# Three groups of rounded matmul inputs begin 64, 64 and 128, and 256 bytes further in their partitions than the weight tiles they are multiplied with

## The chip, the core and the metric

The kernel runs on one core of a Trainium2 chip. The metric is the device time of one execution in microseconds; a time "before" is the median of three executions, and a profile is one further execution recorded by the hardware profiler. SBUF is the on-chip memory of 128 partitions; an address below is a place in bytes within each partition. TensorE (PE in the rows) multiplies; VectorE (DVE), ScalarE (ACT) and GpSimd (POOL) compute element by element; SyncE (SP) issues most of the loads.

## What is computed

Two models, one after the other, on x of 256 tokens by 1024 features in float32, batch one.

```
first block, layer 0: h = rmsnorm(x); proj = h @ rec_w_in          # 1024 x 4624
                      LRU branch and SSD branch; x = x + mixed @ rec_w_out
                      x = x + (silu(g) * u) @ ffn_w_down           # g, u = split(rmsnorm(x) @ ffn_w_gate_up), hidden 2816
first block, layer 1: q, k, v = rmsnorm(x) @ att_w_qkv; three dilated windows; x = x + o @ att_w_out
                      the same feed-forward with its own weights
second block, twice:  h = norm(x) * (1 + scale) + shift; p = h @ w_in   # into 18 pieces
                      MLA branch, RWKV-7 branch, gated linear attention branch
                      merged = sum of sigmoid(gate) * branch; x = x + gate * norm(merged @ w_out)
```

## The kernel before

Features lie along partitions, tokens along the free dimension. A weight matrix comes in units of 1024 x 128 (eight tiles of 128 x 128), and a matmul multiplies one tile of 128 x 128 (the stationary operand, which a separate weight load brings in) with 128 x 256 moving elements. Most products are split in three: the weights are rounded to float32r (`high`) and the rest is kept (`low`), and so is the input. For each of the eight tiles three matmuls add into one bank: high weights with high input, high weights with low input, low weights with high input. A unit is therefore 24 matmuls.

`multiply_unit` (L669) does this for a unit of a `Stream`, from L705, or from L694 for jobs in which the input is the stationary operand and the weights move (`by_token`); the first two units of some jobs go through L664 in pieces, two tiles at a time. The feed-forward has its own loop: `ffn_pe` (L1488) multiplies through `three_passes` (L1478), whose three matmuls are L1483, L1484 and L1485. Its up stage goes in halves of 48 matmuls (two column groups of 128, eight tiles, three passes; 22 halves a layer, the first from L1498), its down stage in eight outputs of two parts of 33 matmuls.

The splitting runs beside it. For a unit, ScalarE (L719) or VectorE (L714) writes the high part and VectorE (L730) the low part. For the feed-forward ScalarE writes the high half (L2382, down L2414) and VectorE the low (L2302, down L2310), each into a slot which the matmuls before have let go.

All these tiles are views of one arena, placed by hand. `aligned` (L206) puts a rounded tile at a multiple of 16 floats (64 bytes) from the arena's start. Counted from there, modulo 512 bytes, the length of one partition of a weight tile, the parts begin at:

| operand | input high, low | weights high, low | used by |
|---|---|---|---|
| `HX` (L334) | 0, 0 | 0, 0 | first projections of the recurrent layer, 36 units; of the second block, 68 units in each of two layers |
| `H_PARTS` (L309) | 0, 0 | 0, 0 | feed-forward up, 44 units' worth in each layer; q, k, v of attention, 24 units |
| `HIDDEN_PARTS` (L311) | 0, 0 | 0, 0 | feed-forward down, 528 matmuls (22 units' worth) in each layer |
| `CQ_HIGH`, `CQ_LOW`, `CKV_HIGH`, `CKV_LOW` | 64, 64 | 0, 0 | MLA jobs `uqn`, `uqr`, `ukn`, `ukv` (the last by token) |
| `R_HIGH`, `R_LOW` | 192, 192 | 0, 0 | `ro` |
| `OG_HIGH`, `OG_LOW` | 192, 64 | 0, 0 | `go` |
| `M_HIGH`, `M_LOW` | 64, 0 | 0, 0 | `out` |
| `DIRECT_HIGH`, `DIRECT_LOW` | 256, 256 | 128, 0 | `rec_ob` |

Tile steps are 512 bytes in the weights and 1024 bytes in the input, so a row of the table holds for all tiles of a job. Two jobs (`dt`, `gl`) load only 16 weight columns. The remaining products (`rec_oa`, `att_out`, `mo`, `gb`, `r`, `v` and others) are in plain float32 with unsplit operands.

Of the kernel before, what the change touches and what calls it, by code (L numbers as in the profile page):

```python
# [26 lines left out]
T = 256  # L27
TT = T // P
D = 1024
DK = D // P  # L30
COLS = 256
# [132 lines left out]
def program(nc, A, out, stop=None):  # L164
    with ExitStack() as ctx:
# [5 lines left out]
        def flat(x):  # L171
            return x.rearrange("p a b -> p (a b)")
# [3 lines left out]
        COMMON = CONST.shape[1] + PACKS * P + 2 * DK * T + 6 * T + 4 + 56  # L176
# [4 lines left out]

        KD_ = FFN // P
        UNIT, RAWS, HIGHS = DK * P, 5, 3
        WHOLE = 2 * KD_ * COLS + 2 * 2 * T
        SPLIT_AT, SPLIT = COMMON + WHOLE, 2 * 2 * DK * COLS + 2 * DK * T + 2 * KD_ * T
        psum = [ctx.enter_context(nc.psum_tensor(f"bank{i}", [P, 512], F32))[:, :] for i in range(8)]
        place, views_made = [0], [0]

        def buf(*shape):
            n = int(np.prod(shape))  # L190
            at = place[0]
            place[0] += n
            assert place[0] <= AR, ("the arena is too small", place[0])
            v = common[:, at:at + n] if at < COMMON else arena[:, at - COMMON:at - COMMON + n]
            if len(shape) == 2:
                v = v.rearrange("p (a b) -> p a b", a=shape[0])
            if len(shape) == 3:
                v = v.rearrange("p (a b c) -> p a b c", a=shape[0], b=shape[1])
            return v

        def shaped(v, shape):
            if len(shape) == 2:
                return v.rearrange("p (a b) -> p a b", a=shape[0])
            return v

        def aligned():  # L206

            place[0] += (COMMON - place[0]) % 16
            return place[0]

        def rounded(*shape, at=None):

            n = int(np.prod(shape))
            if at is None:
                at = aligned()
                place[0] += n
            assert COMMON <= at and at + n <= AR, ("the arena is too small", at)
            views_made[0] += 1
            with ExitStack() as room:
                if at > COMMON:  # L220
                    room.enter_context(nc.sbuf_tensor(f"below_{views_made[0]}", [P, at - COMMON], F32))
                v = room.enter_context(nc.sbuf_tensor(f"rounded_{views_made[0]}", [P, n], F32R))
            return shaped(v[:, :], shape)
# [10 lines left out]
        def in_place(*shape):  # L234

            v = rounded(*shape, at=aligned())
            return buf(*shape), v
# [24 lines left out]

        with nc.sbuf_tensor("whole", [P, WHOLE], F32) as whole, nc.sbuf_tensor("parts", [P, SPLIT], F32R) as parts:
            pass


        first_base = base + WHOLE
        place[0] = base + WHOLE

# [29 lines left out]
        WHOLE_AT, WHOLE_N = UNIT + UNIT // 2, KD_ * P  # L299
# [4 lines left out]
        slot_floats = DK * COLS  # L304
# [1 line left out]

        UP_W = [[x.rearrange("p (k c) -> p k c", k=DK) for x in pair] for pair in part_slots]
        DOWN_W = [[x[:, 0:KD_ // 2 * P].rearrange("p (k c) -> p k c", c=P) for x in pair] for pair in part_slots]
        H_PARTS = [parts[:, (4 + e) * slot_floats:(5 + e) * slot_floats].rearrange("p (k t) -> p k t", t=T) for e in range(2)]  # L309
        hidden_at = 6 * slot_floats  # L310
        HIDDEN_PARTS = [parts[:, hidden_at + e * KD_ * T:hidden_at + (e + 1) * KD_ * T].rearrange("p (k t) -> p k t", t=T) for e in range(2)]  # L311
        place[0] = first_base
        Q, K, SQA, RS = (buf(DK, T) for _ in range(4))
        assert place[0] == SPLIT_AT + 4 * slot_floats
        place[0] += 2 * DK * T
        VT, O, SQK = buf(TT, D), buf(DK, T), buf(DK, T)
        ROT = O
        SC, PR, PT = ([buf(CAUSAL) for _ in range(n)] for n in (2, 4, 4))
# [9 lines left out]


        place[0] = base  # L330
        assert WHOLE_AT + 2 * WHOLE_N <= HIGHS * UNIT + 2 * DK * T
        lent = place[0]
        UNIT_HIGH = [rounded(UNIT) for _ in range(HIGHS)]
        HX = [rounded(DK, T) for _ in range(2)]  # L334
        UNIT_RAW, UNIT_LOW = zip(*[in_place(UNIT) for _ in range(RAWS)])
        assert place[0] == base + WHOLE
        M, M_LOW = in_place(DK, T)
# [71 lines left out]
        BDT, KDT, VTK, KKT = ([buf(D), None] for _ in range(4))  # L409
        after_tokens = place[0]  # L410
        AN[0], TURNED[0], GN[0] = (buf(16, CH) for _ in range(3))
        assert place[0] <= lent + HIGHS * UNIT + 2 * DK * T
        place[0] = after_tokens
        place[0] += D
        VTK[1], KKT[1], KDT[1] = flat(V_)[:, 0:D], buf(D), flat(V_)[:, D:2 * D]
        BDT[1] = AN[1].rearrange("p h c -> p (h c)")

# [461 lines left out]
        def gained_high_act(k, gain):  # L879

            act.activation(H_PARTS[0][:, k, :], X[:, k, :], ACT.Copy, scale=gain(k))\
               .then_inc(first_high.sem, 1)

        def gained_low_v(ks, gain):

            for k in ks:
                dve.wait_ge(first_high.sem, first_high.due(dve))
                dve.scalar_tensor_tensor(H_PARTS[1][:, k, :], X[:, k, :], gain(k), H_PARTS[0][:, k, :].bitcast(F32), ALU.mult, ALU.subtract)\
                   .then_inc(first_split.sem, 1)
# [27 lines left out]
        def shift_act(l):  # L917

            for k in range(DK):
                act.wait_ge(scaled.sem, scaled.due(act))  # L920
                act.activation(HX[0][:, k, :], H[:, k, :], ACT.Identity, bias=MODS[l][:, k:k + 1])\
                   .then_inc(layer_high.sem, 1)
# [74 lines left out]
        def unit_columns(w, lo, c=P, k=0):  # L997
            v = w.rearrange("(k p) n -> p k n", p=P)
            return lambda i, slot: [(slot[:, :, 0:c], v[:, k:k + DK, lo + i * P:lo + i * P + c])]
# [4 lines left out]

        def first_proj(w, n, lo, high, rhs=HX):
            return Stream(n, 2 * n, rhs, unit_columns(w, lo), high=high)

        rec_xb0, rec_xb1 = first_proj(w_in, 1, 3 * D, "vector"), first_proj(w_in, 5, 3 * D + COLS, "scalar")
        rec_x = first_proj(w_in, 4, 0, "scalar")
        rec_dt = Stream(2, 1, HX, unit_columns(w_in, 4608, 16), high="vector", width=16)  # L1010
        rec_gate = first_proj(w_in, 4, D, "vector")
        rec_za, rec_zb = first_proj(w_in, 1, 2 * D, "vector"), first_proj(w_in, 3, 2 * D + COLS, "scalar")
        rec_oa = Stream(4, 8, MIX[:, 0:DK], unit_columns(A["rec_w_out"][0], 0))
        rec_ob = Stream(4, 8, (DIRECT_HIGH, DIRECT_LOW), unit_columns(A["rec_w_out"][0], 0, P, DK), high="scalar", highs=OUT_HIGHS)
        att_q, att_k = (first_proj(w_qkv, 4, n * D, "scalar", H_PARTS) for n in range(2))
        att_v = [Stream(2, 4, H_PARTS, token_columns(w_qkv, 2 * D + n * 512), kt=4, width=COLS, high="scalar", by_token=True) for n in range(2)]
        att_out = Stream(4, 8, O, unit_columns(A["att_w_out"][0], 0))
# [17 lines left out]
        def second_jobs(l):  # L1035
# [9 lines left out]
            def proj(name, n, high=None, at=0):  # L1045
                return Stream(n, 2 * n, HX if high else H, columns(w, IN_AT[name] + at * COLS), high=high)

# [11 lines left out]
            def head_loads(v, kt, heads, lo, c):  # L1059
# [5 lines left out]
                "cq": proj("cq", 2, "vector"), "ckv": proj("ckv", 1, "vector"),  # L1065
                "kr": Stream(1, 1, HX, kr_loads, high="vector", per=2),
                "wl": Stream(1, 1, HX, columns(w, IN_AT["wl"]), high="vector"),
                "gl": Stream(1, 1, HX, columns(w, IN_AT["gl"], 16), high="vector", width=16),
# [419 lines left out]
        def ffn_pe(l, sums, summed):  # L1488
# [4 lines left out]
            for k in range(0, DK, 2):  # L1493
                pe.wait_ge(first_split.sem, first_split.due(pe, 2))
                for m in range(2):
                    for a, b in ((0, 0), (0, 1), (1, 0)):
                        for kk in (k, k + 1):
                            last = pe.matmul(psum[0][:, m * T:m * T + T], UP_W[0][a][:, kk, m * P:m * P + P], H_PARTS[b][:, kk, :],  # L1498
                                             start=(m, kk, a, b) == (0, 0, 0, 0), stop=kk == DK - 1 and a == 1, skip_group_check=True)
# [6 lines left out]
            def up_half(s, j):  # L1506
                pe.wait_ge(lo_ready[s].sem, j + (turns + 1))
                for m in range(2):
                    last = three_passes(psum[s][:, m * T:m * T + T], UP_W[s], slice(m * P, m * P + P), DK, H_PARTS, True, True)
                last.then_inc(product[s].sem, 1)  # L1510
# [7 lines left out]
            with pe.Fori(0, DK // 2) as j:  # L1518
                for q in range(2):
                    pe.wait_ge(hidden_ready.sem, UPS * l + (UPS + 1) // 2)  # L1520
                    pe.wait_ge(evicted[q].sem, j + down)
                    pe.wait_ge(lo_ready[0].sem, j * 2 + (turns + UPS + q + 1))
                    three_passes(psum[q][:, 0:T], DOWN_W[0], slice(0, P), UPS, [x[:, 0:UPS] for x in HIDDEN_PARTS], True, False)\
                        .then_inc(first_part_used.sem, 1)
                    pe.wait_ge(hidden_ready.sem, UPS * (l + 1))
                    pe.wait_ge(lo_ready[1].sem, j * 2 + (turns + UPS + q + 1))
                    three_passes(psum[q][:, 0:T], DOWN_W[1], slice(0, P), UPS, [x[:, UPS:] for x in HIDDEN_PARTS], False, True)\
                        .then_inc(product[q].sem, 1)
# [776 lines left out]
        def ffn_v(l):  # L2305
# [7 lines left out]
            def up_turn(j, more):  # L2313
# [5 lines left out]
                else:  # L2319
# [8 lines left out]
                dve.wait_ge(vector_step.sem, vector_step.due(dve))  # L2328
                dve.tensor_copy(two(HIDDEN_PARTS[0], j), hidden)\
                   .then_inc(hidden_hi_ready.sem, 1)  # L2330
                dve.wait_ge(hidden_hi_ready.sem, j + (UPS * l + 1))
                dve.tensor_tensor(two(HIDDEN_PARTS[1], j), hidden, two(HIDDEN_PARTS[0], j).bitcast(F32), ALU.subtract)\
                   .then_inc(hidden_ready.sem, 1)
# [1505 lines left out]
```

## Time and profile before

| | |
|---|---|
| median of three executions | 1972.92 us (1972.18 to 1974.24) |
| profiled execution, first to last instruction | 1965.3 us |
| TensorE busy | 1887.5 us, 96% |
| VectorE busy | 1340.6 us, 68% |
| ScalarE busy | 746.8 us, 38% |
| mean DMA rate | 149 GB/s |

The profiled execution is given by its span alone; the median lies 7.6 us above it. Consecutive matmuls overlap in the record, each being shown for 283 ns from its start although the next starts long before, so the time that one costs is not its duration: it is the step from one start to the next. The timeline gives a run of matmuls as its start, its length and its count, and the step is the length less the last one's duration, divided by the count less one.

### The profile page before, as it was taken

To read this page: it belongs to the slowest core of one execution; us is meant where nothing else is said; L and a number is where in the kernel's file an instruction comes from. 1 tells how busy PE (TensorE), PEld (TensorE's weight loads), DVE (VectorE), ACT (ScalarE), POOL (GpSimd) and SP (SyncE) were. 2 spreads that over 40 slices of the span, in tenths; PEclk is the share of its full clock that TensorE was granted. 3 is DMA by queue.
4 is the path that set the end of the run, shared out by engine and by line. 5 is a ranking of instruction groups with operands and counts; after the bars stand their busy time and mean duration, and the time that the engine had idled before them with its cause. 6 is when DMAs were issued, how large, how long until landed. Compare 5 with 4: busy or idle time off the path is not lost.

```text
span 1965.3 us, 42020 instructions
## 1 busy us (share of the span) xinstructions
PE 1887.5 (96%) x18191; PEld 1755.6 (89%) x18191; DVE 1340.6 (68%) x1755; ACT 746.8 (38%) x1099; POOL 89.0 (5%) x131
## 2 busy tenths in 40 slices
PE   7999999999899999999999999998999999999999
PEld 7987999998699999998887799997998887889988
DVE  8897688657648866864676459666764766458755
ACT  5573433444533332222234333254223233325154
POOL 2000000000400000001000000000002000000000
PEclk9999999999999999999999999999999999999999
DMA  8554477964347785653540145554662542035644
GB/s 221 140 151 150 143 250 252 272 185 129 98 134 255 246 255 129 163 161 99 148 129 25 46 119 163 140 151 118 162 179 81 151 132 62 25 98 162 166 116 138
DMA packets 473225, 291.90 MB, mean 149 GB/s; under 512 B 26775, under 2 KB 467580, under 8 KB 472872
## 3 DMA queue, kind: packets, MB, share of 16 engines
q1 hardware_dynamic: 466720, 262.13, 47.6%
q0 software_dynamic: 5312, 25.32, 3.4%
q10 hardware_dynamic: 1032, 2.11, 0.4%
q8 instruction: 124, 2.03, 0.4%
q14 instruction: 37, 0.30, 0.1%
HBM read 287.95 MB, written 1.05 MB: 147 GB/s over the span
## 4 chain that ended last, share of the span: by engine, by line
PE 83%; DVE 11%; ACT 3%; issue 2%; DMA 1%; POOL 0%; DVEq 0%; ACTq 0%
PE bank L705 40%; PE bank L1483 6%; PE bank L1485 6%; PE bank L1484 6%; PE bank L694 3%; DVE rounded L730 3%; PE bank L664 3%; PE bank L946 3%; PE bank L1689 1%; PE bank L1676 1%; PE bank L1113 1%; ACT rounded L719 1%; PE bank L938 1%; PE bank L1657 1%; DVE rounded L714 1%
## 5 line engine op out<-in xcount | busy, mean ns | idle before, releaser
L705 PE MATMUL bank<-rounded 128*128 128x256 f32 (+1 forms) x5160 | 631.4, 283 | 9.7 <-DVE rounded L730 7.4
L705 PEld LDWEIGHTS bank<-rounded 128*128 128x128 f32 (+1 forms) x5160 | 617.8, 189 | 18.6 <-DVE rounded L730 10.5
L730 DVE TENSOR_TENSOR rounded<-arena,rounded 128x1024 fp32r<-128x1024 f32 (+1 forms) x275 | 332.0, 1214 | 78.0 <-ACT rounded L719 70.8
L1483 PE MATMUL bank<-parts 128*128 128x256 f32 x1024 | 290.3, 283 | 1.0 <-DVE parts L2310 1.0
L1484 PE MATMUL bank<-parts 128*128 128x256 f32 x1024 | 289.8, 283 | 0.0
L1485 PE MATMUL bank<-parts 128*128 128x256 f32 x1024 | 289.8, 283 | 0.0
L770 ACT ACTIVATE arena<-bank 128x512 f32<-128x512 f32 x114 | 67.7, 597 | 357.3 <-PE bank L705 344.3
L705 PE MATMUL bank<-common,arena 128*128 128x256 f32 x896 | 199.4, 380 | 0.0
L1483 PEld LDWEIGHTS bank<-parts 128*128 128x128 f32 x1024 | 196.6, 192 | 1.4 <-issue 1.3
L1484 PEld LDWEIGHTS bank<-parts 128*128 128x128 f32 x1024 | 196.6, 192 | 0.1
L1485 PEld LDWEIGHTS bank<-parts 128*128 128x128 f32 x1024 | 196.6, 192 | 0.0
L719 ACT ACTIVATE rounded<-arena 128x1024 fp32r<-128x1024 f32 x144 | 150.5, 1055 | 116.5 <-PE bank L705 75.8
L705 PEld LDWEIGHTS bank<-common,arena 128*128 128x128 f32 x896 | 168.2, 189 | 26.8 <-issue 2.3
L714 DVE CAST rounded<-arena 128x1024 fp32r<-128x1024 f32 (+1 forms) x131 | 89.2, 681 | 72.9 <-PE bank L705 47.1
L2382 ACT ACTIVATE parts<-whole 128x2048 fp32r<-128x2048 f32 x44 | 84.2, 1916 | 131.0 <-PE bank L1485 103.9
L2302 DVE TENSOR_TENSOR parts<-whole,parts 128x2048 fp32r<-128x2048 f32 x44 | 100.7, 2292 | 20.1 <-ACT parts L2382 19.4
L705 PE MATMUL bank<-arena 128*128 128x256 f32 x416 | 91.1, 379 | 0.0
L946 PE MATMUL bank<-common,arena 128*128 128x128 f32 x519 | 78.1, 285 | 12.2 <-DMA common<-in_const 6.8
L705 PEld LDWEIGHTS bank<-arena 128*128 128x128 f32 x416 | 78.9, 190 | 11.5 <-issue 1.0
L2310 DVE TENSOR_TENSOR parts<-whole,parts 128x1408 fp32r<-128x1408 f32 x32 | 52.0, 1625 | 39.5 <-ACT parts L2414 39.5
L946 PEld LDWEIGHTS bank<-common,arena 128*128 128x128 f32 x519 | 58.6, 145 | 22.0 <-DMA common<-in_const 6.8
L2414 ACT ACTIVATE parts<-whole 128x1408 fp32r<-128x1408 f32 x32 | 44.1, 1379 | 69.6 <-PE bank L1485 60.7
(409 smaller groups left out, 2402.6 us busy)
## 6 DMA issues: line engine op xcount, KB each, us to landing
arena<-in_w_in SPq DMA_DIRECT2D x190, 512.0 KB, 3.8
whole<-in_ffn_w_gate_up SPq DMA_DIRECT2D x44, 1024.0 KB, 5.2
arena<-in_ada_w POOLq DMA_DIRECT2D x32, 768.0 KB, 6.4
whole<-in_ffn_w_down SPq DMA_DIRECT2D x16, 1408.0 KB, 7.2
arena<-in_rec_w_in SPq DMA_DIRECT2D x36, 512.0 KB, 3.8
arena<-in_att_w_qkv SPq DMA_DIRECT2D x24, 512.0 KB, 3.9
arena<-in_rec_w_out SPq DMA_DIRECT2D x16, 512.0 KB, 3.8
arena<-in_mla_w_o SPq DMA_DIRECT2D x16, 512.0 KB, 3.9
```

The source lines that it names most:

```text
L664: last = pe.matmul(psum[s][:, i * T:i * T + T], w[a][:, kk, :], job.rhs[b][:, kk, :], start=(i, kk, a, b) == (0, 0, 0, 0), stop=kk == job. ...
L705: last = pe.matmul(psum[s][0:c, m % 2 * T:m % 2 * T + T], w[a][:, k, cols], x[b][:, k, :], start=(k, a, b) == (0, 0, 0), stop=k == job.kt ...
L714: write(high_view(job_of[u], u), raw_view(job_of[u], u, UNIT_RAW)).then_inc(done.sem, 1)
L719: high_parts(act, lambda to, frm: act.activation(to, frm, ACT.Copy), high_by_act[0].pop(0), unit_high_s)
L730: dve.tensor_tensor(raw_view(job_of[u], u, UNIT_LOW), raw, high_view(job_of[u], u).bitcast(F32), ALU.subtract)\
L770: return lambda i, bank, done, rounds: act.activation(two(dst, i, lo), bank, func).then_inc(done, 1)
L946: last = pe.transpose(bank[:, n * P:n * P + P], x, ident)
L1483: pe.matmul(bank, w_hi, x_hi, start=start and k == 0, stop=False)
L1484: pe.matmul(bank, w_hi, x_lo, start=False, stop=False)
L1485: last = pe.matmul(bank, w_lo, x_hi, start=False, stop=stop and k == n - 1)
L2302: dve.tensor_tensor(UP_W[s][1], WHOLE_UP[s], UP_W[s][0].bitcast(F32), ALU.subtract)\
L2382: act.activation(UP_W[s][0], WHOLE_UP[s], ACT.Copy)\
```

## The change

The arena grows by 128 floats (512 bytes) for the `whole` part and by 256 floats for the `parts`, and three groups of inputs begin a little further: `HX` by 16 floats for both parts, `H_PARTS` by 16 floats (high) and 32 floats (low), `HIDDEN_PARTS` by 64 floats for both parts (and 128 floats of room). Weight tiles, and all else that moves, move by whole multiples of 128 floats (512 bytes). No instruction is added or taken away.

```diff
-        WHOLE = 2 * KD_ * COLS + 2 * 2 * T
-        SPLIT_AT, SPLIT = COMMON + WHOLE, 2 * 2 * DK * COLS + 2 * DK * T + 2 * KD_ * T
+        LINE = 128
+        X_SHIFT, H_SHIFT, HIDDEN_SHIFT = (16, 16), (16, 32), (64, 64)
+        WHOLE = 2 * KD_ * COLS + 2 * 2 * T + LINE
+        SPLIT_AT, SPLIT = COMMON + WHOLE, 2 * 2 * DK * COLS + 2 * DK * T + 2 * KD_ * T + 2 * LINE
...
-        H_PARTS = [parts[:, (4 + e) * slot_floats:(5 + e) * slot_floats].rearrange("p (k t) -> p k t", t=T) for e in range(2)]
-        hidden_at = 6 * slot_floats
-        HIDDEN_PARTS = [parts[:, hidden_at + e * KD_ * T:hidden_at + (e + 1) * KD_ * T].rearrange("p (k t) -> p k t", t=T) for e in range(2)]
+        h_at = 4 * slot_floats
+        H_PARTS = [parts[:, h_at + H_SHIFT[e] + e * slot_floats:h_at + H_SHIFT[e] + (e + 1) * slot_floats].rearrange("p (k t) -> p k t", t=T) for e in range(2)]
+        hidden_at = 6 * slot_floats + LINE
+        HIDDEN_PARTS = [parts[:, hidden_at + HIDDEN_SHIFT[e] + e * KD_ * T:hidden_at + HIDDEN_SHIFT[e] + (e + 1) * KD_ * T].rearrange("p (k t) -> p k t", t=T) for e in range(2)]
...
-        HX = [rounded(DK, T) for _ in range(2)]
+        x_room = rounded(2 * DK * T + LINE)
+        HX = [shaped(x_room[:, X_SHIFT[e] + e * DK * T:X_SHIFT[e] + (e + 1) * DK * T], (DK, T)) for e in range(2)]
```

The other lines of the diff make the same room in the places that share this memory.

## Rows read from the trace of the kernel before

**Rows 1.** The page: span, TensorE's share, its granted clock, and the chain.

```profile
span 1965.3 us, 42020 instructions
...
PE 1887.5 (96%) x18191; PEld 1755.6 (89%) x18191; DVE 1340.6 (68%) x1755; ACT 746.8 (38%) x1099; POOL 89.0 (5%) x131
...
PEclk9999999999999999999999999999999999999999
...
PE 83%; DVE 11%; ACT 3%; issue 2%; DMA 1%; POOL 0%; DVEq 0%; ACTq 0%
PE bank L705 40%; PE bank L1483 6%; PE bank L1485 6%; PE bank L1484 6%; PE bank L694 3%; DVE rounded L730 3%; PE bank L664 3%; PE bank L946 3%; PE bank L1689 1%; PE bank L1676 1%; PE bank L1113 1%; ACT rounded L719 1%; PE bank L938 1%; PE bank L1657 1%; DVE rounded L714 1%
```

**Rows 2.** Groups by line and form, TensorE: count, busy us, mean ns, idle before.

```profile
L705 PE MATMUL bank<-rounded 128*128 128x256 f32 x5088 | 623.2, 283 | 9.7 <-DVE rounded L730 7.4 <-ACT arena L770 1.6 <-ACT common L3260 0.6
L1483 PE MATMUL bank<-parts 128*128 128x256 f32 x1024 | 290.3, 283 | 1.0 <-DVE parts L2310 1.0
...
L705 PE MATMUL bank<-common,arena 128*128 128x256 f32 x896 | 199.4, 380 | 0.0
L705 PE MATMUL bank<-arena 128*128 128x256 f32 x416 | 91.1, 379 | 0.0
```

**Rows 3.** Inputs at 0: timeline of an HX run; one feed-forward line, 230 to 330.

```profile
27.82 48.40 PE L705 MATMUL bank<-rounded 128*128 128x256 f32 x402
```

```profile
L1484 PE MATMUL bank<-parts x279: 283/283/283, 229.8 to 329.8; 128*128 128x256 f32 x140
```

**Rows 4.** Inputs at 0 but 16 weight columns (`dt`): timeline, and its weight loads.

```profile
76.18 2.78 PE L705 MATMUL bank<-rounded 128*128 128x256 f32 x23
```

```profile
L705 PEld LDWEIGHTS bank<-rounded x22: 94/94/94, 76.4 to 78.8; 128*16 128x16 f32 x22
```

**Rows 5.** Both inputs at 64: timeline of `uqn` with `uqr`, `ukn`'s second unit, `ukv`.

```profile
846.10 17.12 PE L705 MATMUL bank<-rounded 128*128 128x256 f32 x144
```

```profile
866.77 2.55 PE L705 MATMUL bank<-rounded 128*128 128x256 f32 x21
```

```profile
871.23 2.28 PE L694 MATMUL bank<-rounded 128*128 128x256 f32 x18
```

**Rows 6.** Both inputs at 192: timeline of `ro`, before and after a stall.

```profile
1196.79 10.48 PE L705 MATMUL bank<-rounded 128*128 128x256 f32 x91
```

```profile
1212.06 5.70 PE L705 MATMUL bank<-rounded 128*128 128x256 f32 x47
```

**Rows 7.** Mixed inputs: `go` (192, 64), `out` (64, 0), `rec_ob` in pieces and by units.

```profile
1314.26 15.95 PE L705 MATMUL bank<-rounded 128*128 128x256 f32 x134
```

```profile
1337.78 13.96 PE L705 MATMUL bank<-rounded 128*128 128x256 f32 x116
```

```profile
198.01 3.16 PE L664 MATMUL bank<-rounded 128*128 128x256 f32 x25
```

```profile
201.12 5.13 PE L705 MATMUL bank<-rounded 128*128 128x256 f32 x42
```

**Rows 8.** Feed-forward up: timelines of ScalarE and VectorE.

```profile
303.33 1.92 ACT L2382 ACTIVATE parts<-whole 128x2048 fp32r<-128x2048 f32 x1 [3.32 <-PE bank L1485]
309.09 1.92 ACT L2382 ACTIVATE parts<-whole 128x2048 fp32r<-128x2048 f32 x1 [3.84 <-PE bank L1485]
```

```profile
305.92 2.29 DVE L2302 TENSOR_TENSOR parts<-whole,parts 128x2048 fp32r<-128x2048 f32 x1
```

**Rows 9.** Feed-forward down: timelines of ScalarE and VectorE.

```profile
377.85 1.38 ACT L2414 ACTIVATE parts<-whole 128x1408 fp32r<-128x1408 f32 x1 [2.64 <-PE bank L1485]
381.75 1.38 ACT L2414 ACTIVATE parts<-whole 128x1408 fp32r<-128x1408 f32 x1 [2.52 <-PE bank L1485]
```

```profile
379.64 1.62 DVE L2310 TENSOR_TENSOR parts<-whole,parts 128x1408 fp32r<-128x1408 f32 x1
```

**Rows 10.** Stretches: busy us by engine, granted clock, DMA share, GB/s.

```profile
24.00:76.00 52.00, 51.51 (x429) 51.30 (x429) 48.44 (x83) 31.57 (x44) 0.00 (x0) 1.00 0.66 179
...
222.00:355.00 133.00, 132.51 (x1101) 132.22 (x1101) 101.31 (x90) 52.86 (x41) 5.30 (x10) 1.00 0.68 225
355.00:413.00 58.00, 58.00 (x486) 58.00 (x485) 38.47 (x35) 24.31 (x25) 7.05 (x8) 1.00 0.95 276
```

More of the change, by code:

```diff
@@ L314, in program @@
         assert place[0] == SPLIT_AT + 4 * slot_floats
-        place[0] += 2 * DK * T
+        place[0] += 2 * DK * T + LINE
         VT, O, SQK = buf(TT, D), buf(DK, T), buf(DK, T)
@@ L330, in program @@
         place[0] = base
-        assert WHOLE_AT + 2 * WHOLE_N <= HIGHS * UNIT + 2 * DK * T
+        assert WHOLE_AT + 2 * WHOLE_N <= HIGHS * UNIT + 2 * DK * T + LINE
         lent = place[0]
         UNIT_HIGH = [rounded(UNIT) for _ in range(HIGHS)]
-        HX = [rounded(DK, T) for _ in range(2)]
+        x_room = rounded(2 * DK * T + LINE)
+        HX = [shaped(x_room[:, X_SHIFT[e] + e * DK * T:X_SHIFT[e] + (e + 1) * DK * T], (DK, T)) for e in range(2)]
         UNIT_RAW, UNIT_LOW = zip(*[in_place(UNIT) for _ in range(RAWS)])
@@ L411, in program @@
         AN[0], TURNED[0], GN[0] = (buf(16, CH) for _ in range(3))
-        assert place[0] <= lent + HIGHS * UNIT + 2 * DK * T
+        assert place[0] <= lent + HIGHS * UNIT + 2 * DK * T + LINE
         place[0] = after_tokens
-        place[0] += D
+        place[0] += D + LINE
         VTK[1], KKT[1], KDT[1] = flat(V_)[:, 0:D], buf(D), flat(V_)[:, D:2 * D]
```

## Prediction

> **What bounds the kernel now.** I read the page first: TensorE is busy for 96% of the span, and it holds 83% of the chain of work that ended last, with the three-pass line L705 alone at 40%, the feed-forward's three lines at 18%, L694 and L664 at 3% each [rows 1]. So a shorter step of the matmuls is worth nearly its whole time. Next the groups by line: 5088 split matmuls come from L705 and some 1024 from each feed-forward line; each is recorded for 283 ns [rows 2]. That is not what one costs. The cost is the step between starts, which only the timeline tells. An `HX` run has 402 matmuls in 48.40 us, (48.40 - 0.28) / 401 = 120.0 ns each; the feed-forward line L1484 starts 279 times from 229.8 to 329.8, 359.7 ns apart, and as it is one of three that is 119.9 [rows 3]. The granted clock in these stretches is 1.00, the 2.4 GHz level [rows 10], so the clock has nothing to give.
>
> **Is 120 ns the floor?** Two kinds of rows say no. `dt` has the same moving input and the same 256 columns, but loads 16 weight columns in place of 128: (2.78 - 0.28) / 22 = 113.6 ns [rows 4]. The matmul itself can go faster; something that comes with the full weight load holds it up. And the kernel contains the experiment already, since some inputs happen to begin elsewhere, relative to their weights, than at 0 modulo 512 bytes:
> - both at 64: (17.12 - 0.28) / 143 = 117.8 ns for 144 matmuls, (2.55 - 0.28) / 20 = 113.5 for the unit after a stall, and 117.6 for the job by token [rows 5];
> - both at 192: (10.48 - 0.28) / 90 = 113.3 for 91 matmuls, and 117.8 after a stall in the same job with the same places [rows 6];
> - mixed: `go` 117.8, `out` (13.96 - 0.28) / 115 = 119.0, `rec_ob` 120.0 in pieces and 118.3 by units [rows 7].
>
> The same line, shape and clock thus has steps of 113.3 to 120.0 ns, and the places differ. What I read from it: while one matmul streams its input, the next one's weights are read; when both begin alike they get in each other's way, always by 6.7 ns; when they don't, by 4.5 ns or by nothing. Which of the last two holds changes at a stall, so it depends on how the two reads fall in time, not on the place alone, and I can't tell in advance which a run will lock into.
>
> The Trainium skill speaks against this change. "TensorE: Matmul & The Clock Gate", section "Step-by-step: what each phase is for", says that TensorE has two independent read ports and that loading the next tile's weights takes nothing from the running matmul's reads; by that rule the places would not matter and the time would stay at 1972.9. The trace disagrees: 120.0 against 113.3 and 117.8 in the rows above.
>
> **The change part by part.** Nothing is issued more or less, so there is only the step of the matmuls whose inputs move. Everything else that moves does so by multiples of 512 bytes, and the relation to its weights, modulo 512, stays; I cost it at nothing. So does writing the inputs 64 bytes further: the CQ and R tiles are written by the same engines at such places now. A unit of 24 matmuls takes 2.88 us at 120.0, 2.827 at 117.8 and 2.72 at 113.3: savings of 0.053 or 0.160 us.
> - `HX`, both 64 further: 36 + 2 x 68 = 172 units. Nearest are the jobs with one common shift [rows 5, 6]. A layer has about 292 matmuls of these near 117.8 and 137 near 113.3, 68% and 32%; by that mix a unit saves 0.68 x 0.053 + 0.32 x 0.160 = 0.087 us, together 15.0 us. Not all counts: between the units TensorE waits now and then for the split (7.4 us of idle before L705 [rows 2]) and a faster run ends in a longer wait. L705's share of the chain is 40% of 1965.3 = 786 us; its matmuls are 5088 at 120 ns and 1312 plain ones, 611 us and 290 us, 901 us in all [rows 1, 2]. So 87% lies on the path: 13.1 us. Bounds: 172 x 0.053 x 0.87 = 7.9 and 172 x 0.160 x 0.87 = 23.9 us.
> - `H_PARTS`, 64 and 128: 2 x 44 units' worth of up and 24 of attention. The passes now differ in shift, as in `go`, `out` and `rec_ob` [rows 7]; nearest is `go`, whose high part is shifted for two passes of three and whose low part by another amount, 117.8: 88 x 0.053 = 4.7 us in the up stage, where matmuls run without a gap and all of it counts, and 24 x 0.053 x 0.87 = 1.1 in attention. Bounds: by `rec_ob` in pieces nothing; by the fastest rows (88 + 24 x 0.87) x 0.160 = 17.4 us.
> - `HIDDEN_PARTS`, both 256: 44 units' worth. No job has 256 with weights at 0 in all three passes, `rec_ob` has it in one. Bounds: nothing, if 256 bytes is as good as 0 again, and 44 x 0.160 = 7.0. I take the mix of the common shifts, 44 x 0.087 = 3.8 us.
>
> Does another engine become late? In the up stage a half takes 5.76 us; the split for the slot that it frees begins on ScalarE at 303.33 and leaves VectorE at 308.21, and the event that ends the next half shows at 309.09, 0.88 us later [rows 8]. At 113.3 a half takes 5.44, and 0.56 is left. In the down stage a part takes 3.90 between ScalarE's starts, and VectorE ends at 381.26, 0.49 before the next [rows 9]; at 113.3 a part takes 3.74, and 0.3 is left. There DMA is busy for 0.95 at 276 GB/s [rows 10]; 2% faster fits, the full 5.6% would just not, in 58 us of each layer, a loss of at most a microsecond.
>
> Sum: 13.1 + 4.7 + 1.1 + 3.8 = 22.7 us. The profiled span of 1965.3 would become 1942.6; with the 7.6 us by which the median stands above it, 1950.
>
> **The rivals.**
> - All three groups lock into the fast step, 113.3. For it: a long run without a stall keeps its state, and feed-forward loops have none for some 185 us. Against it: the long 64-byte run is at 117.8 [rows 5]. 23.9 + 17.4 + 7.0 = 48.3 us: 1925.
> - The small gains only: 64 always gives 117.8, the pair 64 and 128 behaves as `out`, 119.0 (24 ns a unit, (88 + 24 x 0.87) x 0.024 = 2.6 us), and 256 counts as 0. 7.9 + 2.6 = 10.5: 1962.
> - The change doesn't do what it says, since the places are not the cause: jobs at 117.8 and 113.3 differ from those at 120 in something else that I took for the place, or the two reads are independent, as the skill's sentence has it. For it: one and the same job shows two steps [rows 6]. Against it: the runs at 0, in two lines of code, both show 120.0 [rows 3], and none of the shifted ones by units does [rows 5 to 7]. 1973.
> - Slower: passes of unequal shift disturb one another. `rec_ob` loses its whole gain when the order of passes changes (120.0 against 118.3) and `out` pays 1.2 ns more than an equal shift of 64 [rows 5, 7]. If 64 and 128 cost as much above 120 as `go` lies below it, 2.2 ns, (88 + 24 x 0.87) x 24 x 2.2 = 5.8 us, and the other groups must give less than that, as they would if 64 and 256 gave nothing: 1979. It decides from a half of the up stage longer than 5.76 us.
>
> **How the numbers follow.** 0.50 for the forecast, 0.20 for the fast step throughout, 0.18 for the small gains, 0.07 for no effect and 0.05 for slower. A measurement of this kernel can tell about 0.2%, 4 us, from no change. The first three are faster by more than that: 0.88; same 0.07; slower 0.05. The range leaves out the last two and a little below the fast case: 1924 to 1966.
>
> **What would show it.** Timelines of an `HX` run, of a half of the up stage and of a down part: steps of 117.8 or 113.3 ns in place of 120.0 confirm the mechanism group by group; recorded durations of 276 or 281 ns in place of 283 go with them. The jobs whose places stay (`uqn`, `ro`, `go`, `out`) should keep their steps, but may lock otherwise. If the up stage's step is near 113.3, the prediction was too cautious by some 9 us there; if the down stage stays at 120.0, 256 bytes equals 0. If the steps shrink and the span doesn't, idle time before L705 put down to the split at L730 has grown. The forecast fails outright if `HX` runs stay at 120.0.

## The result, and the profile after

The changed kernel takes 1960.72 us (median of four executions, 1958.26 to 1965.46) against 1972.55 for the kernel before, 0.9946 of its time with an interval of 0.9932 to 0.9961: 11.8 us less, where 22.7 were forecast. A ratio here is an estimate from all executions and not the quotient of the two medians; by it the saving is 10.6 us. The profiled execution took 1960.96 us for a span of 1959.2.

The page of the changed kernel; under PE is its busy time, PEclk is the granted clock in tenths, and the last two lines are the chain of work that ended last. Lines of code stand four further down than before (L705 is L709 now, L1484 is L1488, L730 is L734).

```profile
span 1959.2 us, 42020 instructions
...
PE 1880.1 (96%) x18191; PEld 1745.0 (89%) x18191; DVE 1340.3 (68%) x1755; ACT 747.2 (38%) x1099; POOL 88.6 (5%) x131
...
PEclk9999999999999998999999999998999999999999
...
PE 79%; DVE 12%; ACT 4%; issue 2%; DMA 1%; POOL 0%; ACTq 0%; DVEq 0%; SPq 0%
PE bank L709 39%; PE bank L1488 6%; PE bank L1487 6%; PE bank L1489 5%; DVE rounded L734 3%; PE bank L698 3%; PE bank L668 3%; PE bank L950 2%; PE bank L1693 1%; PE bank L1680 1%; ACT rounded L723 1%; DVE rounded L718 1%; PE bank L1117 1%;
```

TensorE holds 79% of the chain in place of 83% [rows 1]; VectorE has 12 in place of 11, ScalarE 4 in place of 3. The other engines are busy for as long as before, and TensorE is busy for 7.4 us less.

Two `HX` runs, from the timeline (start, length, engine, line, count): the one that [rows 3] show before, and one in the second block.

```profile
28.82 45.39 PE L709 MATMUL bank<-rounded 128*128 128x256 f32 x384
```

```profile
797.82 10.36 PE L709 MATMUL bank<-rounded 128*128 128x256 f32 x90
```

The steps are (45.39 - 0.28) / 383 = 117.8 ns and (10.36 - 0.28) / 89 = 113.3 ns, where before all were 120.0. Both steps of the jobs that happened to lie aside [rows 5, 6] have come to `HX`. Taken from the single starts, in stretches of six steps, about 1032 of some 5970 split matmuls outside the feed-forward lie near 113.3 (252 before) and 4632 near 117.8 (1362 before).

The feed-forward line L1488, up stage and then down stage of a layer (count, recorded durations, first and last start):

```profile
L1488 PE MATMUL bank<-parts x283: 274/280/282, 230.0 to 329.7; 128*128 128x256 f32 x142
```

```profile
L1488 PE MATMUL bank<-parts x56: 283/283/283, 699.9 to 719.7; 128*128 128x256 f32 x56
```

Up: 99.7 / 282 / 3 = 117.8 ns, with recorded durations of 280. Down: 19.8 / 55 / 3 = 120.0, with 283. So 64 and 128 help as forecast, and 256 bytes does nothing.

The two profiled spans lie 6.1 us apart, the medians 11.8. The difference goes with TensorE's clock. In the profiled executions its mean is 0.994 before and 0.990 after. One stretch where they part, from the view by stretches (length, busy time of PE, PEld, DVE, ACT and POOL, granted clock, DMA share, GB/s), first before, then after:

```profile
143.00:149.50 6.50, 6.03 (x48) 5.28 (x46) 6.19 (x10) 3.79 (x3) 0.00 (x0) 1.00 0.46 137
149.50:156.50 7.00, 5.21 (x20) 3.71 (x20) 6.46 (x13) 1.49 (x2) 0.00 (x0) 1.00 0.00 0
```

```profile
143.00:149.50 6.50, 5.07 (x37) 3.93 (x35) 6.19 (x10) 3.51 (x3) 0.00 (x0) 1.00 0.29 85
149.50:156.50 7.00, 5.86 (x12) 4.02 (x13) 5.43 (x13) 1.49 (x2) 0.00 (x0) 0.51 0.00 0
```

The granted clock falls to 0.51, the 1.2 GHz level, in the execution in which the matmuls before had more gaps (TensorE was busy for 5.07 us of 6.50), and stays at 1.00, 2.4 GHz, in the other (6.03 of 6.50). The stages around have gaps in both kernels, and such stretches differ from execution to execution: of 50 executions of the kernel before, the ten with a mean clock of 0.993 took 1967.0 us on average, and the eight with 0.990 took 1972.3. A span of one execution is therefore good to some 5 us here, and medians are compared below.

### The profile page after: what moved, and what is told of

It is laid out like the page before. It is cut to its first block, busy times and chain, and to the rows that moved or that the text cites. A ratio compares the mean times of both kernels' runs of the same rounds, so it can differ in the third digit from the quotient of the medians.

```text
span 1959.2 us, 42020 instructions
## 1 busy us (share of the span) xinstructions
PE 1880.1 (96%) x18191; PEld 1745.0 (89%) x18191; DVE 1340.3 (68%) x1755; ACT 747.2 (38%) x1099; POOL 88.6 (5%) x131
## 3 DMA queue, kind: packets, MB, share of 16 engines
q10 hardware_dynamic: 1032, 2.11, 0.4%
## 4 chain that ended last, share of the span: by engine, by line
PE 79%; DVE 12%; ACT 4%; issue 2%; DMA 1%; POOL 0%; ACTq 0%; DVEq 0%; SPq 0%
PE bank L709 39%; PE bank L1488 6%; PE bank L1487 6%; PE bank L1489 5%; DVE rounded L734 3%; PE bank L698 3%; PE bank L668 3%; PE bank L950 2%; PE bank L1693 1%; PE bank L1680 1%; ACT rounded L723 1%; DVE rounded L718 1%; PE bank L1117 1%; PE bank L942 1%; PE bank L1661 1%
## 5 line engine op out<-in xcount | busy, mean ns | idle before, releaser
L709 PE MATMUL bank<-rounded 128*128 128x256 f32 (+1 forms) x5160 | 622.7, 281 | 11.0 <-DVE rounded L734 8.7
L709 PEld LDWEIGHTS bank<-rounded 128*128 128x128 f32 (+1 forms) x5160 | 607.8, 186 | 21.2 <-DVE rounded L734 12.8
L734 DVE TENSOR_TENSOR rounded<-arena,rounded 128x1024 fp32r<-128x1024 f32 (+1 forms) x275 | 331.9, 1214 | 76.8 <-ACT rounded L723 69.3
L1488 PE MATMUL bank<-parts 128*128 128x256 f32 x1024 | 287.7, 281 | 0.0
L709 PE MATMUL bank<-common,arena 128*128 128x256 f32 x896 | 199.4, 380 | 0.0
L1487 PEld LDWEIGHTS bank<-parts 128*128 128x128 f32 x1024 | 195.2, 191 | 2.8 <-issue 1.4
L1488 PEld LDWEIGHTS bank<-parts 128*128 128x128 f32 x1024 | 193.7, 189 | 0.1
L1489 PEld LDWEIGHTS bank<-parts 128*128 128x128 f32 x1024 | 193.2, 189 | 0.0
L709 PEld LDWEIGHTS bank<-common,arena 128*128 128x128 f32 x896 | 168.1, 189 | 26.9 <-issue 2.3
L709 PE MATMUL bank<-arena 128*128 128x256 f32 x416 | 93.0, 385 | 0.0
L709 PEld LDWEIGHTS bank<-arena 128*128 128x128 f32 x416 | 80.4, 194 | 12.6 <-issue 1.5
L950 PE MATMUL bank<-common,arena 128*128 128x128 f32 x519 | 78.3, 285 | 13.1 <-DMA common<-in_const 7.1
```

Of the source, the lines that this page charges most:

```text
L709: last = pe.matmul(psum[s][0:c, m % 2 * T:m % 2 * T + T], w[a][:, k, cols], x[b][:, k, :], start=(k, a, b) == (0, 0, 0), stop=k == job.kt ...
L734: dve.tensor_tensor(raw_view(job_of[u], u, UNIT_LOW), raw, high_view(job_of[u], u).bitcast(F32), ALU.subtract)\
L950: last = pe.transpose(bank[:, n * P:n * P + P], x, ident)
L1487: pe.matmul(bank, w_hi, x_hi, start=start and k == 0, stop=False)
L1488: pe.matmul(bank, w_hi, x_lo, start=False, stop=False)
L1489: last = pe.matmul(bank, w_lo, x_hi, start=False, stop=stop and k == n - 1)
```

## The experiments

**Steps alone.** A kernel of matmuls with the three passes of a unit on tiles that are written once; the inputs' distance is changed, with a run without a gap and one after a pause for each. In outline:

```
for k in range(8):
    for a, b in ((0, 0), (0, 1), (1, 0)):       # high, low
        matmul(bank, weights[a][:, k, :], inputs[b + shift][:, k, :])
```

> A kernel of its own, which computes nothing of the reference: it copies x to the output and multiplies one unit of rounded weights with one rounded input over and over, 24 matmuls a unit in the three passes, for 20 pairs of shifts of the high and the low input. For each pair one unit at 0, then without a gap four units at the shift, then a pause in which VectorE works, then three units at the shift. Theory A (what counts is the place of the input relative to the next weights modulo 256 bytes): 120.0 ns a matmul at shifts of 0, 256 and 512 bytes, 113.3 to 118 at all others, and the same shift may settle at either of 113.3 and 117.8, before and after the pause. Rival B (modulo 512 bytes, and the down stage of the feed-forward kept its 120.0 for another reason, such as its split or its loads): at 256 bytes 113.3 to 118, at 512 bytes 120.0. Rival C (the place is not the cause): all pairs alike.

The timeline of its runs without a gap, with the inputs 0, 64, 128, 192 and 256 bytes further than the weights:

```profile
25.78 7.48 PE L39 MATMUL bank<-tiles 128*128 128x256 f32 x61
...
98.82 7.35 PE L39 MATMUL bank<-tiles 128*128 128x256 f32 x61
...
122.72 8.47 PE L39 MATMUL bank<-tiles 128*128 128x256 f32 x70
...
147.77 8.44 PE L39 MATMUL bank<-tiles 128*128 128x256 f32 x73
...
172.80 6.40 PE L39 MATMUL bank<-tiles 128*128 128x256 f32 x52
```

The steps are 120.0, 117.8, 118.7, 113.3 and 120.0 ns. 320 gave 117.7, 384 118.7, 448 113.3 and 512 again 120.0: the pattern repeats after 256 bytes, not 512. That alone takes `HIDDEN_PARTS` out of the sum. Mixed pairs (high, low): 64 with 128 gave 117.7 and 128 with 64 118.9; 192 with 64 gave 117.8 and 64 with 0 118.9, as the jobs with these places had, `go` with 117.8 and `out` with 119.0 [rows 7]. Every run after a pause agreed with the one without a gap but for 0 with 64 (117.8, then 120.1), so that 64 seemed to be 117.8 for good and 192 to be 113.3. That was wrong, as the run on restarts below shows.

**The groups one by one.** Each is the changed kernel with one group's shift left and the others taken back.

```diff
-        X_SHIFT, H_SHIFT, HIDDEN_SHIFT = (16, 16), (16, 32), (64, 64)
+        X_SHIFT, H_SHIFT, HIDDEN_SHIFT = (0, 0), (0, 0), (64, 64)      # HIDDEN only
+        X_SHIFT, H_SHIFT, HIDDEN_SHIFT = (16, 16), (0, 0), (0, 0)      # HX only
+        X_SHIFT, H_SHIFT, HIDDEN_SHIFT = (0, 0), (16, 32), (0, 0)      # H only
```

`HIDDEN_PARTS` alone:

> Only the down stage's input is shifted, by 256 bytes. Theory A: no gain, ratio 0.999 to 1.001, the down stage's step stays at 120.0 ns. Rival B: the stage gains when the rest of the kernel is left alone, up to 7 us, ratio down to 0.9965.

1970.34 against 1968.63 us, 1.0011 (1.0002 to 1.002): no gain, if anything 2 us more. Its down stage, line L1488:

```profile
L1488 PE MATMUL bank<-parts x56: 282/284/284, 700.0 to 719.8; 128*128 128x256 f32 x56
```

19.8 / 55 / 3 = 120.0 ns, as before.

`HX` alone:

> Only HX is shifted, by 64 bytes in both parts. If the gain is that of the matmuls alone, some 8 us by the stages of the two traces: ratio about 0.996. If the whole of the change's 12 us came from elsewhere (H_PARTS, or a difference between executions), less than 4 us, above 0.998.

1961.57 against 1968.63 us, 0.9967 (0.9954 to 0.9981): 7.1 us less (3.7 to 9.1). From the single starts the split matmuls outside the feed-forward step by 117.3 ns on average, by 119.1 in the kernel before: 1.8 x 5800 = 10.4 us of steps saved (720 matmuls near 113.3, 4458 near 117.8). A third of it doesn't come out of the time, going by the medians.

`H_PARTS` alone:

> Only H_PARTS is shifted, by 64 and 128 bytes. By the stages of the two traces 4 us in the two up stages and 1 to 1.5 in attention: ratio about 0.997. With e3 the two should add up to the change's 0.9946; if they don't, something joins them, or the executions scatter by that much.

1964.57 against 1968.63 us, 0.9984 (0.9975 to 0.9993): 4.1 us less by the medians, 3.1 by the ratio. The up stage of the first layer:

```profile
L1488 PE MATMUL bank<-parts x283: 275/281/282, 229.9 to 329.7; 128*128 128x256 f32 x142
```

99.8 / 282 / 3 = 118.0 with its one stall, 117.8 from the single starts. The three runs sum to 7.1 + 4.1 - 1.7 = 9.5 us, and the change took 11.8; the intervals of the four (each 2 to 3 us either way) cover that.

**Other places, and weights that move.** The kernel of matmuls again, with inputs at places about 192 and with weights set aside.

> The kernel of e1 with other places, now two pauses of different length for each, and the weights shifted too. It computes nothing of the reference. First the inputs at 0, 144, 160, 176, 192, 208, 224, 240 and 248 bytes with weights at 0, then inputs, weights (high, high) 0 and 64; 0 and 192; 64 and 64; 192 and 192; 0 and 256; 64 and 128; then inputs at 192 with the low weights at 64; inputs 192, 128; 128, 192; 224, 192. Theory (only input less weights modulo 256 counts): weights at 64 act as inputs at 192, 113.3 ns; weights at 192 as inputs at 64, 117.8; equal shifts of both and 256 as 0, 120.0; inputs at 64 with weights at 128 as 192, 113.3. Rival (the inputs' own place counts, as they are the ones shifted in the kernel): 64 and 64 at 117.8, 0 and 64 at 120.0. For the places around 192 I expect a band at 113.3 some 32 to 64 bytes wide.

About 192 there is no band: 144 gave 118.7, 160 117.4 to 118.8, 176 119.3, 208 119.1, 224 118.3, 240 117.1 and 248 120.0, and 192 itself 113.3 in all three runs; it is a sharp place. Weights and inputs both at 64, both at 192, and weights at 256 with inputs at 0 gave 120.0: what counts is the distance between the two, modulo 256, as the prediction read it (with 512 for 256). But weights at 64 with inputs at 0, a distance of 192, gave 117.8 where 113.3 was expected, inputs at 64 with weights at 128, the same distance, gave 113.3, and weights at 192 with inputs at 0, a distance of 64, gave 113.3 without a gap and 117.8 after a pause. So the distance doesn't fix which of the two steps a run gets.

**All at 192, and one at a time.**

```diff
-        X_SHIFT, H_SHIFT, HIDDEN_SHIFT = (16, 16), (16, 32), (64, 64)
+        X_SHIFT, H_SHIFT, HIDDEN_SHIFT = (48, 48), (48, 48), (48, 48)  # all
+        X_SHIFT, H_SHIFT, HIDDEN_SHIFT = (16, 16), (16, 32), (48, 48)  # HIDDEN
+        X_SHIFT, H_SHIFT, HIDDEN_SHIFT = (48, 48), (16, 32), (64, 64)  # HX
```

All three:

> All three groups are shifted by 192 bytes in both parts. If the step there is 113.3 ns as in e1, a unit saves 0.160 us: the up stages 14 us, the down stages up to 7, attention 3, HX up to 24, together some 45 us, ratio 0.977. Rival: a faster TensorE runs into the split (its slack in the down stage was 0.49 us before, 0.3 then) and into the loads; then the down stage gives 0 to 3 us and the HX jobs end in longer waits, together 25 to 30 us, ratio 0.986. If a pause makes HX fall back to 117.8, as in one job of before, HX gives no more than at 64: ratio 0.985.

1944.05 against 1972.02 us, 0.9857 (0.9842 to 0.9872): faster than the kernel before and than the change. It isn't the 0.977 that 113.3 ns throughout would have brought. Its first `HX` run and a part of its layer 1 down stage:

```profile
28.72 45.51 PE L709 MATMUL bank<-rounded 128*128 128x256 f32 x385
```

```profile
L1488 PE MATMUL bank<-parts x57: 281/281/281, 714.9 to 734.7; 128*128 128x256 f32 x57
```

Both have 117.8 ns, though the distance is 192. The up stage, which the expectation had at 113.3, is the same; in layer 1 it has one stall in this stretch and steps of 117.8 on either side:

```profile
L1488 PE MATMUL bank<-parts x283: 281/281/287, 579.8 to 679.9; 128*128 128x256 f32 x142
```

So the shortfall stands in the steps first: from the single starts the up stage gains about 5.5 us in the two layers, not 14. About 2680 of its 5940 split matmuls outside the feed-forward are near 113.3.

`HIDDEN_PARTS` at 192:

> The changed kernel, with HIDDEN_PARTS shifted by 192 bytes in place of 256. Theory A: the down stage's step falls from 120.0 to 113.3 ns, 1056 x 6.7 = 7.0 us less, ratio to before about 0.991. If the split or the loads bound the stage at once, its step falls all the same but stalls between parts take it back: 0.994 as for the change.

1955.19 against 1972.02 us, 0.9921 (0.9907 to 0.9934). Down stage:

```profile
L1488 PE MATMUL bank<-parts x57: 281/281/281, 714.9 to 734.7; 128*128 128x256 f32 x57
```

117.9 ns in place of 120.0: the group whose move had done nothing now gains, and the ratio falls by 0.0025 (intervals 0.0013 to 0.0015 either way). From the single starts the two layers' down stages step by 116.0 and 117.6 ns on average, 3.4 us on 2 x 528 matmuls; 0.0025 of 1970 is 4.9. Theory A had 113.3 throughout, 7.0 us: the runs at 117.8 keep half of it back.

`HX` at 192:

> The change with HX at 192, 192 in place of 64, 64; the other two groups as in the change (H_PARTS 64 and 128, HIDDEN_PARTS 256). All three groups at 192 took 0.9857 of the time before and the change with HIDDEN_PARTS alone at 192 took 0.9921. If the distance between these, 12.6 us, is HX's, this run gives 0.9946 less 0.0064 = 0.988, 1949 us, with HX steps mostly at 113.3 outside of the long first run. If it is H_PARTS' (64 and 128 to 192, 192: 88 units at up to 0.106 us, at most 9.3 us), HX at 192 is worth as much as at 64 and this run gives 0.994, 1960 us.

1954.04 against 1968.45 us, 0.9914 (0.9895 to 0.9933), between the two expectations. The same first run as above:

```profile
28.82 45.38 PE L709 MATMUL bank<-rounded 128*128 128x256 f32 x399
```

(45.38 - 0.28) / 398 = 113.3 ns, in the same stage and at the same distance at which the kernel with all three at 192 had 117.8. On average the split matmuls step by 115.4 ns, 1.6 less than in the changed kernel, some 9 us over 5770 of them; 0.9946 - 0.9914 of 1970 us is 6.3. Again some is missing, and the waits put down to the low split (`DVE rounded L734`) are 11.5 us here.

**What sets the step.** The kernel of matmuls at 64 and at 192, in 16 stretches each, with a pause of another length before each but the first; then both again while ScalarE copies tiles, and again while DMAs land. The edit, shortened:

```diff
-                units(4, banks[1], high, low).then_inc(paused, 1)
+                for i in range(16):            # shift 16 or 48 floats; pause of 512 + 53 i elements
+                    units(2, banks[1], shift).then_inc(paused, 1)
+                    pe.wait_ge(resumed, n)
```

> A kernel of matmuls alone that computes nothing of the reference: the three passes of a unit with both inputs at 64, then at 192, each in 16 stretches of two units (48 matmuls) with pauses of 16 different lengths between them; first with nothing beside it, then while ScalarE copies tiles of 128x2048 without end, then while DMAs of 1 MB land without end. It asks what makes a run lock into 113.3 or 117.8 ns. Theory A: the moment of the restart sets it, so that the step changes from stretch to stretch with the length of the pause, with nothing beside it already; by the jobs with one common shift in the kernel before about a third of the 96 stretches at 113.3 and two thirds at 117.8, alike for 64 and 192. Theory B: the place sets it (64 always 117.8 and 192 always 113.3 when nothing runs beside, as in the two kernels of matmuls before this one), and traffic of other engines or of DMAs throws a run out of it: the first 32 stretches are all alike within a place, and mixed ones stand in the sections with ScalarE or DMA. Theory C: neither changes it, 64 is 117.8 and 192 is 113.3 in all six sections; then what the kernel shows beside that comes from something that is not in this run.

The timeline at 64 with nothing beside, pauses growing downward (in brackets the idle time before a stretch):

```profile
31.84 5.92 PE L40 MATMUL bank<-tiles 128*128 128x256 f32 x48 [0.71 <-DVE scratch L67]
38.61 5.92 PE L40 MATMUL bank<-tiles 128*128 128x256 f32 x48 [0.85 <-DVE scratch L67]
45.42 5.71 PE L40 MATMUL bank<-tiles 128*128 128x256 f32 x48 [0.89 <-DVE scratch L67]
52.08 5.92 PE L40 MATMUL bank<-tiles 128*128 128x256 f32 x48 [0.95 <-DVE scratch L67]
59.00 5.92 PE L40 MATMUL bank<-tiles 128*128 128x256 f32 x48 [1.00 <-DVE scratch L67]
65.99 5.71 PE L40 MATMUL bank<-tiles 128*128 128x256 f32 x48 [1.06 <-DVE scratch L67]
```

And at 192:

```profile
154.17 5.73 PE L40 MATMUL bank<-tiles 128*128 128x256 f32 x48 [0.84 <-DVE scratch L67]
160.80 5.92 PE L40 MATMUL bank<-tiles 128*128 128x256 f32 x48 [0.89 <-DVE scratch L67]
167.67 5.73 PE L40 MATMUL bank<-tiles 128*128 128x256 f32 x48 [0.95 <-DVE scratch L67]
174.41 5.73 PE L40 MATMUL bank<-tiles 128*128 128x256 f32 x48 [1.00 <-DVE scratch L67]
181.19 5.92 PE L40 MATMUL bank<-tiles 128*128 128x256 f32 x48 [1.06 <-DVE scratch L67]
```

A stretch of 5.92 us has settled at 117.8 ns and one of 5.71 or 5.73 at 113.3 (the first steps after a pause are longer, so the row's own quotient is no step). Nothing differs between the stretches of one place but the pause: that part of theory A holds. Its "alike for 64 and 192" doesn't; the place sets the odds. At 64 there are 4 fast stretches of 16 with nothing beside, 2 with ScalarE and 3 with DMAs, 9 of 48 together; at 192 there are 10, 10 and 11, 31 of 48. The first stretch of each 16 has no pause before it, and without one all three at 64 are slow and all three at 192 fast; that leaves 9 and 28 of 45 restarts. Traffic beside it changes neither count by more than two, so theory B falls, and C with it. The length of the pause alone doesn't fix the step: at 64 the fast stretches stand behind 0.89, 1.06, 1.28 and 1.45 us of idle time with nothing beside, and behind 0.84 and 1.17 beside ScalarE.

**Where the rest of the saving went.** The low split of a weight unit, which TensorE waits for, cut to an eighth; once with all shifts at 0 and once with `HX` at 64. The edit, shortened:

```diff
-    w = high_view(job, u), raw_view(job, u, UNIT_LOW)
+    w = high_view(job, u), high_view(job, u)
...
-    dve.tensor_tensor(low, raw, high, ALU.subtract)
+    dve.tensor_tensor(low[:, 0:1, :], raw[:, 0:1, :], high[:, 0:1, :], ALU.subtract)
```

> The kernel before with the low split of a weight unit cut to its first tile, an eighth of VectorE's 1.21 us each (it leaves out seven eighths of the units' low weights; the third pass multiplies with the high weights a second time, so that TensorE has the same 24 matmuls at the same places). Nothing of the inputs is moved. It is the base for the next run: how much of the time before is waiting for this split. The waits put down to it come to 9.7 us at TensorE, so this kernel should take up to some 10 us less than before, 0.995 to 1.000.

1946.09 against 1969.88 us, 0.9883 (0.9865 to 0.99). The expectation, up to 10 us, was far too small: 23.8 us go with this cut, more than the 9.7 us of the row that it was taken from:

```profile
PE bank L705 <- DVE rounded L730: 9.7, 12, 1.6
```

That row is one line's waits for one instruction. The page's span and line of the engines, and the first stretch of [rows 10], in this kernel:

```profile
span 1945.4 us, 42020 instructions
...
PE 1883.3 (97%) x18191; PEld 1756.0 (90%) x18191; DVE 1100.0 (57%) x1755; ACT 746.4 (38%) x1099; POOL 88.3 (5%) x131
```

```profile
24.00:76.00 52.00, 52.00 (x436) 52.00 (x435) 32.67 (x85) 32.28 (x44) 0.00 (x0) 1.00 0.65 176
```

Span less busy time, TensorE is idle for 62.1 us here and was for 77.8 before [rows 1]. So 15.7 of the 19.9 us between the two profiled spans do show as idle time, spread over more rows: the waits for the same split at L664 and L694, and waits for other instructions of VectorE, which come earlier when it has less to do, as in these two rows of before:

```profile
PE bank L1198 <- DVEq L2502: 2.6, 1, 2.6
PE bank L1348 <- DVEq L2034: 1.6, 1, 1.6
```

The first is 1.5 here and the second is gone. A matmul is recorded for 283 ns from its start, so a wait shorter than some 160 ns lies beneath it and no row has it; such waits, and the hidden beginnings of the longer ones, are within the other 4.2 us, by which the busy time is shorter. In the first long run VectorE is busy for 32.67 us of 52, where it was for 48.44 [rows 10], and TensorE shows no gap at all.

> The same cut with HX at 64, 64 (the other two groups at 0, 0), against the run just ahead of it. With the full split the shift of HX saved 10.4 us of matmul steps, of which 6.4 to 7.1 us came out of the time. Theory A: the rest was lost in waits for VectorE's low split; with that split cut away nearly all of the steps' saving comes out, and the two short kernels lie 9 to 10.5 us apart. Theory B: it was lost elsewhere (restarts of TensorE, ScalarE's part of the split, loads); the two lie 6 to 7 us apart as before.

1935.5 us, 10.6 less than the run ahead of it (ratios 0.9822 and 0.9883, each 0.002 either way). The steps of the two differ by 1.5 ns on 5830 matmuls, some 9 us, and this time all of it comes out, against 7.1 of 10.4 with the whole split. That speaks for theory A and doesn't show it: the five executions of the two kernels scatter by 5.0 and 8.6 us, and 10.6 and 7.1 don't differ by more than their errors. The page of the kernel with `HX` alone doesn't show it either: its TensorE is idle for 78.9 us (a span of 1958.1 less 1879.2 busy), 1.1 more than before.

## Why the prediction was right or wrong

- **The mechanism** was right: TensorE sets the time, and its step depends on where the moving input lies against the weights. "120 is not the floor" held in all three groups at 64, 128 or 192 bytes. The rival by which the places are not the cause is out: the first kernel of matmuls changed nothing else. The Trainium skill, "TensorE: Matmul & The Clock Gate", section "Step-by-step: what each phase is for", says that loading the next tile's weights takes nothing from the running matmul's reads; by that rule the places would not matter. For this shape the runs disagree: 120.0 against 113.3 ns for the same matmuls. That it is the two reads that meet is still a reading, since no row shows a read; what is shown is that the distance between the operands counts (moved together by 64 or 192 they give 120.0) and that 16 weight columns in place of 128 give 113.6 at distance 0 [rows 4]. What failed are sizes of terms of the sum, in the order of what they cost: `HX`, `HIDDEN_PARTS`, `H_PARTS`.
- **`HX`, 13.1 us forecast, 7.1 measured.** Two factors of the term were too big. The mix: I took 32% at 113.3 from jobs at 64 and at 192 together [rows 5, 6]. The restarts show that the odds differ, 31 of 48 at 192 and 9 of 48 at 64; `HX` was moved to 64, so [rows 5] alone should have been used, where 21 of 183 matmuls are near 113.3. Measured steps saved are 10.4 us (12.1 in the changed kernel, with attention's share of `H_PARTS`), forecast 15.0. The share on the path: I took 0.87 from L705's share of the chain; 7.1 of 10.4 is 0.68. With the low split cut down the saving comes out whole, so the missing part points to VectorE, busy for 48.44 of 52 us in the first long run [rows 10]; as 10.6 and 7.1 us don't differ by more than their errors, where this part went is not shown. I had looked for an engine that becomes late in the feed-forward only, and there was none there that mattered.
- **`H_PARTS`, 5.8 us forecast, 4.1 measured** (1.4 to 4.9 by the interval). The step of the up stage is 117.8 as read off `go` [rows 7], and 88 units at 0.053 us stand. What a single run can't tell is whether the rest is scatter or waits in attention.
- **`HIDDEN_PARTS`, 3.8 us forecast, nothing measured.** The failed step is the value between its bounds: "256 bytes is as good as 0 again" was the lower one, and I took the mix of common shifts. `rec_ob`, the only job with 256 in it, in one pass of three, was the nearest row and had 120.0 ns in pieces and 118.3 by units [rows 7], both slower than that mix. I took 512 bytes, the length of a weight tile, for the period; it is 256: inputs at 256 and at 512 both gave 120.0, and the down stage stayed at 120.0.
- **The sum**: 7.1 + 4.1 + 0 = 11.2 by the separate runs (9.5 with the 1.7 us by which `HIDDEN_PARTS` alone was slower), 11.8 for the change. The "small gains only" rival forecast 1962 and has two of its three conditions: 64 mostly at 117.8, and 256 equal to 0. Its third, 64 and 128 at 119.0 as in `out`, did not come; that its 10.5 us lie so near is in part luck, as it had `H_PARTS` too low (2.6) and `HX` too high (7.9).
- **Slower** by passes of unequal shift did not come: at 117.8 ns a half of the up stage takes 5.65 us, and the bound was 5.76.
- **Late next**: from 349 to 415 us, in the first layer's down stage ScalarE waited twice, 5.3 us in all, for `ffn_w_down` to land, where before only TensorE was waited for, and TensorE stood still once more than before, for 0.6 us. The forecast named a loss of at most a microsecond there, but for a faster down stage, and this one is as slow as before. Whether the faster up stage brings it is not shown: the kernel with `H_PARTS` alone has the same up stage and no such stop.

The view of ScalarE's waits in that stage, before and after:

```profile
ACT parts L2414 <- PE bank L1485: 29.7, 12, 3.2
```

```profile
ACT parts L2418 <- PE bank L1489: 25.0, 11, 3.3
...
ACT parts L2418 <- DMA whole<-in_ffn_w_down: 5.3, 2, 4.4
```

What stays open: why the moment of a restart decides between 113.3 and 117.8, and why the odds at 192 are three times those at 64. No run here controls the restart finely enough, and the long first run shows the cost: at 192 it was 113.3 in one kernel and 117.8 in the other. That two reads collide was not tested apart from the places either.

## What to carry to other kernels

Read the step between starts, not the recorded duration, and compare it between jobs of the same shape: where it differs, look at the addresses of the two operands of TensorE, modulo 256 bytes. In this shape, set inputs 192 bytes away from their weights rather than 64, and never by a multiple of 256; here that was worth 1.4% for no instruction. It betters the odds of the fast step and doesn't guarantee it: the up stage, which seldom restarts, ran at 117.8 ns at 192 too. A saving per matmul counts only as far as the engine that prepares the operands keeps up. What that engine costs is not in one row of waits: add up TensorE's idle time over all rows, and shorten the engine's work to see the rest.

## What the hardware showed that was not expected

- The period is 256 bytes, and 192 is a sharp place: 113.3 ns there, 119.3 at 176 and 119.1 at 208. Not every place off the multiples of 256 helps: 248 gave 120.0.
- One and the same loop has two steady steps, 113.3 and 117.8 ns; a pause some 50 ns longer can change it from one to the other, and then it stays (384 and 399 matmuls in the long runs). Little is enough to change it: with `HIDDEN_PARTS` at 192 the first layer's down stage went from 117.8 to 113.3 ns behind a single step of 126 ns, which no row shows as a wait (from the single starts, at 377.5 us).
- Taking 241 us out of VectorE's work (1340.6 to 1100.0 us busy) took 23.8 us off a kernel in which TensorE was busy for 96%. The one row of waits that names the split at L705 had 9.7 us; TensorE's idle time over all rows fell by 15.7.
